# Eight modulation tiles of the last layer, weighed at the seam from the experts to the hybrid mixer

## The edit

The eight tiles are multiplied inside `scaled_T("x3")`: four ahead of the first token tile's products, three ahead of the second's, one behind them. The five idle products that stood ahead of the first are dropped. The banks of PSUM are given by hand. SyncE issues the eight loads ahead of those of qkv, and ScalarE copies the result ahead of the first qkv block.

```diff
-            KEPT_BUSY = {("x2", 1): 2, ("x3", 0): 5, ("f0", 1): 4, ("x4", 1): 2, ("f1", 1): 4}
+            KEPT_BUSY = {("x2", 1): 2, ("f0", 1): 4, ("x4", 1): 2, ("f1", 1): 4}
...
-            def scaled_T(tag, gates_of=None, after_first=None):
+            def scaled_T(tag, gates_of=None, after_first=None, beside=None, banks=None):
...
-                        next_bank((tag, t, h))
+                        next_bank((tag, t, h), banks[t][h] if banks else None)
...
-                    keep_busy(result((tag, t, 0)), KEPT_BUSY.get((tag, t), 0))
+                    if beside:
+                        beside(t)
+                    else:
+                        keep_busy(result((tag, t, 0)), KEPT_BUSY.get((tag, t), 0))
...
-            turn[0] = 6
-            scaled_T("x3", "mod2_0")
+            turn[0] = 3
+            def last_modulation(t):
+                for k in (range(4), range(4, 7))[t]:
+                    modulation_part("mod2_1", 0, k, 0)
+
+            scaled_T("x3", "mod2_0", beside=last_modulation, banks=((1, 2), (5, 1)))
+            modulation_part("mod2_1", 0, KT - 1, 0)
...
-            rotating[0] = 5
-            def beside_heads2(i):
-                if i % 2 == 0:
-                    modulation_part("mod2_1", 0, i // 2, 5)
-
-            attention("gq", 16, scores2, values2, beside_heads2)
+            attention("gq", 16, scores2, values2)
...
             for ff in range(14):
+                if ff == 0:
+                    keep_rows("mod2_1", 0)
...
             attention("gq", WP2)
-            keep_rows("mod2_1", 0)
...
             expert_down_in(N_EXPERTS - 1)
+            mod_in("mod2_1", T["w_mod_2"][1], 0)
             for i in range(4):
                 weights_in(("qkv", i), ...
...
             proj_in("hyb", T["hyb_w"], 1536, 512, "z")
-            mod_in("mod2_1", T["w_mod_2"][1], 0)
```

## What the kernel has to compute

```python
def ada_terms(cond, w_mod, b_mod):
    m = jax.nn.silu(cond) @ w_mod + b_mod
    return jnp.split(m, 6, axis=-1)
...
for layer in range(DEPTH_2):
    sh1, sc1, gt1, sh2, sc2, gt2 = ada_terms(c[:, None, :], w_mod[layer], b_mod[layer])
    a = modulate_2(rms_norm_2(h, g_mix_pre[layer]), sh1, sc1)
    ...
    h = h + gt1 * rms_norm_2(y, g_mix_post[layer])
    f = swiglu_ffn(modulate_2(rms_norm_2(h, g_ffn_pre[layer]), sh2, sc2), w_ffn_in[layer], w_ffn_out[layer])
    h = h + gt2 * rms_norm_2(f, g_ffn_post[layer])
```

## The kernel as it stood

| What | Value |
|---|---|
| median of 3 runs | 2539.39 us (2539.31 to 2543.81) |
| the profiled execution, its span | 2536.68 us, 2534.9 us |
| TensorE busy | 2129.6 us (84%) |
| VectorE, ScalarE busy | 705.0 us (28%), 341.0 us (13%) |
| DMA | 755.26 MB, mean 298 GB/s |
| granted TensorE clock, mean | 0.954 |

### Profiler output for the unedited kernel

One profiled execution on the slowest core, in us unless ns is written; L12 is line 12 of the kernel. 1 busy time (PEld: TensorE's weight loads), 2 busy tenths in 40 slices (PEclk: granted clock), 3 DMA queues, 4 the chain that ended last, 5 costly groups with the idle time before them and its releaser, 6 DMA issues. The chain is left out here.

```text
span 2534.9 us, 35270 instructions
## 1 busy us (share of the span) xinstructions
PE 2129.6 (84%) x15498; PEld 1244.9 (49%) x15498; DVE 705.0 (28%) x1196; ACT 341.0 (13%) x688; POOL 107.1 (4%) x123
## 2 busy tenths in 40 slices
PE   7999998666666776588889866688999999999999
PEld 2445755223222332254445522255786884767873
DVE  4475642010100111021222210056552320651000
ACT  3002320000100000010111000032432000231000
POOL 0001100000000000001101100000210000100000
PEclk8999999888989999989999989899999999999999
DMA  9777148999999999999999999964303983314550
GB/s 384 268 290 296 65 178 350 427 428 429 422 422 422 424 420 421 406 424 423 424 423 424 424 422 427 426 231 138 113 2 127 304 312 110 121 57 141 159 207 25
DMA packets 152186, 755.26 MB, mean 298 GB/s; under 512 B 13465, under 2 KB 77081, under 8 KB 103394
## 3 DMA queue, kind: packets, MB, share of 16 engines
q1 hardware_dynamic: 152034, 753.01, 74.3%
HBM read 751.92 MB, written 1.05 MB: 297 GB/s over the span
## 5 line engine op out<-in xcount | busy, mean ns | idle before, releaser
L1275 PE MATMUL psum<-ring,arena 128*32 128x320 f32 x4032 | 389.9, 505 | 193.0 <-DMA ring<-w_up_dram 104.2
L1366 PE MATMUL psum<-ring,arena 128*32 128x512 f32 x1344 | 220.0, 675 | 144.3 <-DMA ring<-w_down_dram 144.3
L749 PE MATMUL psum<-arena,ring 128*128 128x256 f32 x1408 | 304.7, 379 | 0.0
L1275 PEld LDWEIGHTS psum<-ring,arena 128*32 128x32 f32 x4032 | 130.5, 119 | 349.2 <-issue 150.8
L749 PEld LDWEIGHTS psum<-arena,ring 128*128 128x128 f32 x1408 | 267.2, 190 | 37.3 <-issue 1.2
L647 PE MATMUL psum<-ring,arena 128*128 128x512 f32 x480 | 209.3, 597 | 5.0 <-DVE arena L1927 2.6
L1366 PEld LDWEIGHTS psum<-ring,arena 128*32 128x32 f32 x1344 | 46.5, 118 | 299.4 <-DMA ring<-w_down_dram 216.2
L647 PEld LDWEIGHTS psum<-ring,arena 128*128 128x128 f32 x480 | 91.3, 191 | 120.4 <-issue 118.2
L2536 DVE COPY arena<-psum 128x512 f32<-128x512 f32 x16 | 11.1, 692 | 415.8 <-PE psum L507 415.8
L780 PE MATMUL psum<-ring,arena 128*128 128x512 f32 x288 | 124.0, 592 | 0.0
L1282 PE MATMUL psum<-ring,arena 128*32 128x64 f32 x2016 | 123.3, 295 | 0.0
(11 more groups left out here) (390 smaller groups left out, 2197.1 us busy)
## 6 DMA issues: line engine op xcount, KB each, us to landing
ring<-w_down_dram SPq DMA_DIRECT2D x82, 1536.0 KB, 20.0
ring<-w_gate_dram SPq DMA_DIRECT2D x78, 1376.0 KB, 17.9
ring<-w_up_dram SPq DMA_DIRECT2D x78, 1376.0 KB, 18.0
ring<-w_mod_dram SPq DMA_DIRECT2D x72, 1024.0 KB, 7.7
ring<-w_gate_dram SPq DMA_DIRECT2D x24, 2752.0 KB, 15.6
ring<-w_up_dram SPq DMA_DIRECT2D x24, 2752.0 KB, 14.9
ring<-w_down_dram SPq DMA_DIRECT2D x15, 3072.0 KB, 17.9
ring<-w_ffn_in_dram SPq DMA_DIRECT2D x88, 512.0 KB, 5.8
```

The costliest lines, as they stand in the source:

```text
L749: ins = nc.tensor.matmul(b[:, i * 256:(i + 1) * 256], ws[k // 4][:, k % 4, u, i * P:(i + 1) * P], R(XT + k * 256, 256), start=(k == 0), st ...
L1275: ins = nc.tensor.matmul(banks[u][c][32 * j:32 * j + 32, 0:GMAIN], x, w3[:, 64 * c:64 * c + 64, QGROUP * j:QGROUP * j + QGROUP], start=not ...
L1366: ins = nc.tensor.matmul(ybanks[half][32 * c:32 * c + 32, :], stationary, w, start=((half, c) not in begun), stop=(unit >= 36), skip_group ...
```

## Measured

Slower: a run takes 0.83% more time than it did.

The kernel after takes 2559.41 us (median of 6 runs, 2553.74 to 2566.44), the kernel before 2539.35 us (6 runs): a ratio of 1.0083, interval [1.0068, 1.0099], so 20 us slower. The profiled execution after took 2553.74 us with a span of 2552.0 us, 17.1 us longer than that of before; its experts happened to end 1.4 us earlier.

What follows compares the result with a forecast made beforehand. At the seam not TensorE but VectorE's wait for post gains, last in the weight queue, was taken to bound the kernel. 18 us lost less 7 saved made 11 slower, perhaps 1 or 2 more for the clock: 2551 us, between 2545 and 2557.

Steps and rivals of the forecast that it cites:

- the direction: Whole kernel: slower at 0.84, within 0.2% at 0.09, faster at 0.07.
- The main cause: At the seam: post gains land near 1703 us instead of 1683.4, so VectorE reaches the convolution about 20 us later.
- The queue: Weight queue at the seam: drains at 406 to 429 GB/s until about 1675 us, then falls to 20 and 8.
- The shift: Weight queue: 8.39 MB of modulation ahead of qkv, q and post gains takes 19.8 us at 424 GB/s.
- the work done ahead of the pause: TensorE at the seam: three qkv column blocks done, then idle until the first transposition near 1710 us; 18 us lost.
- the chain from the gains to the transposition: At the seam: gains, gates, pads, convolution, then TensorE's transposition; only about 1.5 us of slack before the change.
- The clock after the pause: TensorE behind the pause at the seam: a lower clock may add 1 or 2 us.
- The saving: Grouped attention: eight modulation tiles of 1.06 us leave TensorE, the first two standing in a wait; 7 us saved.
- The sum: Whole kernel: 18 us lost, 7 saved, 11 slower; a lower clock may add 1 or 2.
- The rival: At the seam: gains do not wait behind weights; 2 us lost against 7 saved, 2534 us; faster had chance 0.07.
- the weighing hides in the seam: At the seam: the modulation products take the place of five idle products.

## Afterwards

### Why the direction was right and the size was not

**The main cause was foreseen.** The prediction said that eight modulation tiles of 1,024 KB, put ahead of the qkv weights, push the gains of the norms 19.8 us back in the one DMA queue, so that they land near 1703 us, and that VectorE, which needs them before the convolution, holds TensorE up. VectorE began the gates at 1702.03 us after a wait of 21.08 us; counted from the end of the experts that is 20.1 us later than before. With the gains alone moved ahead of the qkv weights, the kernel took 2542.53 us against 2541.46 us for the kernel before (ratio 1.0008, interval [0.9997, 1.002]) where the changed kernel's ratio is 1.0083. And the kernel before, with its gains alone issued late, took 2551.95 us against 2539.86 us. At the end of the attention, counted from the end of the experts, the changed kernel lay 18.8 us behind the kernel before, and moving the gains alone took away 17.5 of them. The place of 1 MB of gains in the order of the loads is the cause of the net loss; what else the seam costs is about what the attention gives back.

**The queue.** The Trainium skill ("DMA: Bandwidth & Descriptors", section "Queues, rings and completion order") says that each DMA engine takes the descriptors of one ring in their order. By that rule a small load behind weights waits for them, and the trace agrees: 11.4 us from issue to landing behind the weights, 4.8 us in an empty queue. But that is the smaller part. Of the 20.1 us, 17.6 lie before the second gain is issued, as SyncE first works through six weight loads, which it issues as slots of the ring come free and while the queue is full; 2.5 lie behind it (11.4 us instead of 8.9). The forecast read 406 to 429 GB/s until 1675 us from the slices; from 1656 to 1675 us they show 356 to 382. The shift came out right all the same.

**The step that failed is the work done ahead of the pause.** The forecast let TensorE finish three column blocks of the qkv projection before it stops for the gains, and so put the loss at 18 us. It had done one block, and 24.2 us were lost at the first transposition, counted from the end of the experts. The banks of PSUM given by hand put the modulation sum into bank 0 of PSUM, where the product of the second block belongs, and ScalarE copied that sum out only behind its wait for the cleared pads, which come after the gates. Two blocks, 8.63 us, followed the late gains instead of running ahead of them. With that copy put ahead of the wait, three blocks did run first and the loss at the first transposition was 18.9 us (49.75 less 30.87 us, from the last expert copy). So the chain from the gains to the transposition was sized right, and the bank added 5.3 us there. In the time of the whole kernel the bank does not show: with the copy put ahead it took 2555.78 us, a ratio of 1.0076, interval [1.0052, 1.01], which overlaps that of the changed kernel.

**The clock after the pause.** The forecast was 1 or 2 us, given without a row. In the changed kernel it is 1.4 us, inside the 24.2: the two blocks took 8.63 us instead of twice 3.62. With the copy put early it was more: the next block took 5.90 us instead of 3.62, and the q projection, some 40 us later, 15.30 instead of 13.90, so that only 1.4 of the 5.3 us were left at the end of the attention. In the changed kernel the granted clock was:

```profile
1685.40:1690.00 4.60, 0.00 (x0) 0.00 (x0) 0.00 (x0) 0.00 (x0) 0.00 (x0) 0.86 1.06 374
1690.00:1706.20 16.20, 0.00 (x0) 0.00 (x0) 3.25 (x5) 0.58 (x1) 0.00 (x0) 0.50 0.60 224
1706.20:1709.00 2.80, 2.76 (x7) 2.23 (x8) 2.16 (x5) 0.37 (x1) 0.00 (x0) 0.50 0.00 0
1709.00:1712.00 3.00, 3.00 (x15) 2.66 (x14) 0.15 (x2) 0.47 (x2) 0.00 (x0) 0.96 0.00 0
```

Each line has the stretch, its length, the busy time of TensorE, weight loads, VectorE, ScalarE and GpSimd, the granted clock, the DMA share and the rate. The clock falls to 0.50, that is 1.2 of 2.4 GHz, while TensorE has nothing to do, and returns only after it has worked again; the first 2.80 us hold 7 products, the next 3.00 us 15. The Trainium skill ("TensorE: Matmul & The Clock Gate", Part 1) names these two levels and idleness as the reason for the lower one, and the trace agrees for this pause. It does not settle the fall told in the last section, behind waits of 0.75 and 2.15 us.

**The saving was mis-sized: 7 us forecast, 5.4 measured.** The forecast took eight tiles of 1.06 us less the two that stand where the attention waits for ScalarE; that is 6.4 us, not 7. From the first scores to the product behind the attention it took 44.46 us before and 39.07 us after. The five later tiles save 4.8 us together, about 1.0 us each, as forecast. The first three save 0.6 us: TensorE waits 5.01 us for ScalarE's first exponentials instead of 2.82, and the half clock behind that wait (0.53 to 0.55 until 1781.6 us before, 0.50 until 1804.8 us after), which before fell in part on the third tile, now falls on the products of the heads.

**The sum.** The forecast had 18 lost, 1 or 2 for the clock and 7 saved. By the two traces 24.2 were lost, the clock in them, and 5.4 saved: 18.8 us. The medians differ by 20.1 us. The rival, that small loads do not wait behind the weights (2534 us), is refuted by the landing at 1702 us. That the weighing hides in the seam held only in part. With the gains in time, the first transposition is still 6.6 us later than before, which cancels the 5.3 us that the attention saves. TensorE then begins qkv 5.7 us later, as qkv's weights stand behind 8.39 MB of modulation (2.3 us, the delay with the gains late) and behind the gains (the rest), and the three blocks take 12.27 us instead of 11.34, their first 3.4 us at a granted clock of 0.50.

### What to carry to other kernels

Moving loads forward in a shared queue moves everything behind them back, in its issue as in its landing; list what lands later and which engine needs it first, and look for the small load that a whole chain hangs on. Before counting the work that an engine can do ahead of a pause, follow each PSUM bank it will need to the instruction that drains it, and that instruction to the waits ahead of it in its own engine's program. A saving that stands where TensorE waits for another engine anyway shrinks there (0.6 us for the first three tiles, 4.8 for the other five). A pause can cost more than its length when the work behind it begins at the lower clock: 8.63 us for two blocks that take 3.62 each at the full one.

### What was not expected of the hardware

The same q projection behind the qkv blocks took 13.90 us in the kernel before, in the changed kernel and in the changed kernel with the gains ahead of qkv. It took 15.30 us in the changed kernel with the modulation sum copied out early, and 16.63 us in the kernel before with its gains issued late, although the short waits right before it are alike (0.75 and 2.15 us). Before the change, and in the kernel before with late gains:

```profile
1728.98 13.90 PE L647 MATMUL psum<-ring,arena 128*128 128x512 f32 x32
...
1738.82 16.63 PE L647 MATMUL psum<-ring,arena 128*128 128x512 f32 x32
```

In the latter the granted clock was 0.50 over the first 5.20 us and 0.99 after:

```profile
1738.80:1744.00 5.20, 5.20 (x9) 2.08 (x8) 4.72 (x8) 0.53 (x2) 0.00 (x0) 0.50 0.04 16
1744.00:1755.30 11.30, 11.30 (x28) 5.04 (x27) 3.88 (x7) 1.34 (x2) 0.00 (x0) 0.99 0.28 94
```

So the same work cost up to 2.7 us more at a place that no edit touched. Why the clock falls there stays open; with one trace of each kernel it is not even shown that it goes with the kernel and not with the single execution.
